# Spreading the query and key rows of the samples by DMA through device memory instead of by TensorE

### What is the reference?

```python
C_new = decay[..., None, None] * C + jnp.einsum('bhs,bhsd,bhse->bhde', w_s, kc, vc)
n_new = decay[..., None] * n + jnp.einsum('bhs,bhsd->bhd', w_s, kc)
num = past_w[..., None] * jnp.einsum('bhtd,bhde->bhte', qs, C) + jnp.einsum('bhts,bhse->bhte', s, vc)
```

### What was edited?

The 32 jobs "kq" on TensorE are gone, and with them their turns in the banks. ScalarE evicts the 8 rows of a head and stores them to a scratch tensor in device memory. GpSimd loads each sample's row (2 KB) from there onto all 128 partitions, with two row buffers in turn (`spread`), and VectorE reads them in SBUF. The rows stay in float32, so their split is gone. GpSimd loads the next state for a buffer one sample later: behind the store of sample n it loads state n + 4, where it loaded n + 5.

```diff
@@ GpSimd
-            nc.gpsimd.memset(qk_rows[:, :].bitcast(F32), 0.0).then_inc(rows_zero, 1)
@@
             def store_state(n):
-                wait_taken(pool, JOB["kq", n // NB, n % NB])
+                pool.wait_ge(state_done, n + 1)
                 pool.dma_start(o_Cs[n].rearrange("p (d e) -> p d e", d=DT), cst_c[:, n % STATES, :, :]
                                ).then_inc(c_out[n % STATES], 16)
@@
+            def spread_row(n):
+
+                pool.dma_start(spread[n % 2], dram_rows[n // NB, n % NB:n % NB + 1, :].broadcast_to([P, 2 * HD])
+                               ).then_inc(row_in[n % 2], 16)
+
+            pool.wait_ge(state_out, 16 * 3)
             for h in range(HEADS):
+                pool.wait_ge(row_out, 16 * (h + 1))
+                for b in range(2):
+                    spread_row(h * NB + b)
                 weight_sums(h)
                 for b in range(NB):
                     n = h * NB + b
                     store_state(n)
-                    if n + STATES < HEADS * NB:
-                        load_state(n + STATES)
+                    if b + 2 < NB:
+                        spread_row(n + 2)
+                    if STATES <= n - 1 + STATES < HEADS * NB:
+                        load_state(n - 1 + STATES)
@@ TensorE
-                elif kind == "kq":
-
-                    wait_taken(pe, JOB["qk", h, 0])
-                    ins = nc.tensor.matmul(out[:, 0:2 * HD], sel2[:, b:b + 1].broadcast_to([P, P]), qk_rows[:, :],
-                                           start=True, stop=True)
@@ ScalarE
                 elif kind == "qk":
 
-                    act.wait_ge(job_done, computed(m))
-                    A(qk_rows[0:NB, :], src[0:NB, :], ACT.Copy).then_inc(qk_hi, 1)
+                    if h:
+                        act.wait_ge(row_out, 16 * h)
+                    take(key, qk_rows[:, :], src[0:NB, :], ACT.Copy)
+                    wait_taken(act, m)
+                    act.dma_start(dram_rows[h], qk_rows[:, :]).then_inc(row_out, 16)
@@ VectorE
-            def sample_state(h, b, src, free):
+            def sample_state(h, b):
 
                 n = h * NB + b
                 state = cst_c[:, n % STATES, :, :]
-                q_row, kd_row = src[:, 0:HD], src[:, HD:2 * HD]
+                q_row, kd_row = spread[n % 2][:, 0:HD], spread[n % 2][:, HD:2 * HD]
                 dve.wait_ge(c_scaled, n + 1)
+                dve.wait_ge(row_in[n % 2], 16 * (n // 2 + 1))
@@
-                elif kind == "qk":
-                    done()
-                    dve.wait_ge(qk_hi, h + 1)
-                    V.tensor_tensor(qk_rows[32:32 + NB, :], src[0:NB, :], qk_rows[0:NB, :], ALU.subtract
-                                    ).then_inc(free, 1)
```

More of the change, by code:

```diff
@@ L154 @@
     for _key in AFTER[_i]:
-        JOB[_key] = M_MIX + len(JOB)
+        if _key[0] != "kq":
+            JOB[_key] = M_MIX + len(JOB)
 M_NORM3 = M_MIX + len(JOB)
@@ L226, in build @@
         cst_c = sb("cst_c", [P, STATES, DT, HD])
-        qk_rows = sb("qk_rows", [P, 2 * HD], F32R)
+        row_b = sb("row_b", [P, 2 * HD])
         fm_rows = sb("fm_rows", [P, 2, NP_], F32R)
@@ L275, in build @@
         hb_l = sb("hb_l", [P, KT, T], F32R, mix_stack)
-        row_i = sb("row_i", [HEADS, T], F32, mix_stack)
+        row_iq = sb("row_iq", [NB, T], F32, mix_stack)
+        row_i, qk_rows = row_iq[0:HEADS, :], row_iq[:, 0:2 * HD]
         row_f = sb("row_f", [HEADS, T], F32, mix_stack)
@@ L313, in build @@
         mix_stack.close()
+        spread = [ssq[:, 0:2 * HD], row_b[:, :]]
+        dram_rows = nc.dram_tensor("dram_rows", (HEADS, NB, 2 * HD), F32, kind="Internal").ap()
         n_cs, n_ho = KT * (CONV_W - 1) * NB, KT * (NB + 1)
@@ L398, in build @@
         fm_ready = sem("fm_ready")
-        qk_hi = sem("qk_hi")
+        row_out = sem("row_out")
+        row_in = [sem(f"row_in{i}") for i in range(2)]
+        state_done = sem("state_done")
         c_in = [sem(f"c_in{i}") for i in range(STATES)]
@@ L904, in small_job @@
                 kind, a, b = key
+                if kind == "kq":
+                    return
                 m = JOB[key]
@@ L1285, in small_job @@
                 kind, h, b = key
+                if kind == "kq":
+                    n = h * NB + b
+                    if n == 0:
+                        wait_taken(act, JOB["srow", 0, 0])
+                    act.wait_ge(c_in[n % STATES], 16 * (n // STATES + 1))
+                    A(cst_c[:, n % STATES, :, :], cst_c[:, n % STATES, :, :], ACT.Identity,
+                      scale=rsb[:, h, 1, b:b + 1]).then_inc(c_scaled, 1)
+                    return
                 m = JOB[key]
@@ L1312, in small_job @@
                     act.wait_ge(rows_ready, 1)
-                    act.wait_ge(rows_zero, 2)
+                    act.wait_ge(rows_zero, 1)
                     A(fm_rows[0:HEADS, 0, :], row_f[:, 0:NP_], ACT.Copy).then_inc(fm_hi, 1)
@@ L1841, in sample_state @@
                 V.tensor_tensor_reduce(kd_row, state[:, 1, :], q_row, 1.0, 0.0, ALU.mult, ALU.add,
-                                       sres[:, 1, b:b + 1]).then_inc(free, 1)
+                                       sres[:, 1, b:b + 1]).then_inc(state_done, 1)
             def sample_outputs(h):
-                wait_taken(dve, JOB["kq", h, NB - 1])
+                dve.wait_ge(state_done, NB * (h + 1))
                 link(V.scalar_tensor_tensor(hm[:, :, NP_:T], sres[:, :, :], QSCALE,
@@ L1851, in small_job @@
                 kind, h, b = key
+                if kind == "kq":
+                    sample_state(h, b)
+                    if b == NB - 1:
+                        sample_outputs(h)
+                    return
                 m = JOB[key]
@@ L1921, in small_job @@
                     sample_denominator(h, src, free)
[L1922 to L1926, removed]
             for i, (what, j) in enumerate(MIX):
```

### What did one profiled run look like?

How to read it: one execution, slowest core, us unless ns; L and a number is a source line. 1 busy time by engine, 2 the same in 40 slices (tenths; PEclk the granted TensorE clock), 3 DMA queues, 4 the chain that set the end, 5 groups by cost and what they waited for, 6 DMA issues and landing times.

```text
span 1402.6 us, 28302 instructions
## 1 busy us (share of the span) xinstructions
PE 1377.4 (98%) x11956; PEld 1345.7 (96%) x11956; DVE 663.4 (47%) x1199; ACT 506.7 (36%) x728; POOL 73.8 (5%) x148
## 2 busy tenths in 40 slices
PE   5999999999999999999999999999999999999997
PEld 4999999999999999999898998999999999999997
DVE  4533332233444776672657486645753333333333
ACT  4422222222233777533353435323452222222221
POOL 1000000001000100000112122100010000000000
PEclk9999999999999999999999999999999999999999
DMA  9644555452233223222353443422222222223221
GB/s 369 224 174 172 198 209 182 166 176 87 84 97 131 98 68 99 96 91 76 101 164 112 151 132 132 151 91 91 91 91 90 90 90 90 90 89 95 85 91 62
DMA packets 50765, 174.41 MB, mean 124 GB/s; under 512 B 6736, under 2 KB 8848, under 8 KB 50288
## 3 DMA queue, kind: packets, MB, share of 16 engines
q1 hardware_dynamic: 37008, 124.94, 26.6%
q10 hardware_dynamic: 7632, 28.87, 5.6%
q0 software_dynamic: 6032, 19.25, 4.0%
HBM read 161.28 MB, written 11.75 MB: 123 GB/s over the span
## 4 chain that ended last, share of the span: by engine, by line
PE 93%; DVE 4%; DMA 1%; ACT 1%; issue 1%; SPq 0%; DVEq 0%; ACTq 0%
PE big L634 50%; PE big L641 25%; PE big L652 6%; PE bank L669 2%; PE bank L944 1%; PE bank L953 1%; PE big L726 1%; PE bank L912 1%; PE bank L959 1%; PE big L746 1%; DMA adaw<-w_ada 1%; DVE xn_l L1516 1%; PE bank L977 1%; PE bank L931 0%; PE bank L685 0%
## 5 line engine op out<-in xcount | busy, mean ns | idle before, releaser
L1429 DVE TENSOR_TENSOR w_l<-raw,w_h 128x1024 fp32r<-128x1024 f32 (+1 forms) x217 | 260.8, 1204 | 383.5 <-ACT w_h L1018 381.1
L634 PE MATMUL big<-xn_h,w_h 128*128 128x260 f32 x2096 | 424.1, 283 | 0.4 <-ACT rg_u L1351 0.4
L634 PE MATMUL big<-xn_l,w_h 128*128 128x260 f32 x2096 | 422.3, 283 | 0.0
L634 PEld LDWEIGHTS big<-xn_h,w_h 128*128 128x128 f32 x2096 | 323.3, 188 | 4.9 <-issue 3.6
L634 PEld LDWEIGHTS big<-xn_l,w_h 128*128 128x128 f32 x2096 | 322.5, 188 | 0.0
L1018 ACT ACTIVATE w_h<-raw 128x1024 fp32r<-128x1024 f32 (+1 forms) x217 | 224.7, 1037 | 255.8 <-PE big L641 234.3
L641 PE MATMUL big<-xn_h,w_l 128*128 128x260 f32 x2096 | 273.2, 283 | 0.0
L641 PEld LDWEIGHTS big<-xn_h,w_l 128*128 128x128 f32 x2096 | 261.2, 188 | 0.0
L634 PE MATMUL big<-hid_h,w_h 128*128 128x260 f32 x564 | 113.3, 282 | 0.0
L634 PE MATMUL big<-hid_l,w_h 128*128 128x260 f32 x564 | 113.1, 282 | 0.0
L634 PEld LDWEIGHTS big<-hid_h,w_h 128*128 128x128 f32 x564 | 86.7, 188 | 0.0
(11 more groups left out here) (383 smaller groups left out, 1634.2 us busy)
## 6 DMA issues: line engine op xcount, KB each, us to landing
raw<-ff_in SPq DMA_DIRECT2D x88, 512.0 KB, 3.5
raw<-w_mix SPq DMA_DIRECT2D x81, 512.0 KB, 3.6
adar<-w_ada ACTq DMA_DIRECT2D x51, 512.0 KB, 5.8
raw<-ff_out SPq DMA_DIRECT2D x32, 512.0 KB, 3.5
adaw<-w_ada SPq DMA_DIRECT2D x17, 512.0 KB, 14.3
cst_c<-st_C POOLq DMA_DIRECT2D x32, 256.0 KB, 4.3
o_Cs<-cst_c POOLq DMA_DIRECT2D x32, 256.0 KB, 3.2
raw<-ff_out SPq DMA_DIRECT2D x16, 384.0 KB, 3.0
```

Source lines behind the costliest of these rows:

```text
L634: nc.tensor.matmul(out[:, hf, 0:HALF], wh[:, w], b[:, k0 + i, hf * HALF:(hf + 1) * HALF], start=first and i == 0 and b is xh, stop=False)
L1429: V.tensor_tensor(w_l[c % RING][:, 0:width], raw[:, c % RING, 0:width], w_h[c % RING][:, 0:width], ALU.subtract).then_inc(w_lo_ready, 1)
```

### How fast was the old version?

| what | value |
|---|---|
| time, median of 3 runs | 1404.12 us (1403.85 to 1404.47) |
| profiled execution, its own time | 1404.36 us |
| its span | 1402.6 us |
| TensorE matmul busy | 1377.4 us, 98% |
| VectorE busy | 663.4 us, 47% |
| ScalarE busy | 506.7 us, 36% |
| GpSimd busy | 73.8 us, 5% |
| granted TensorE clock, mean | 0.998 |
| mean traffic | 124 GB/s |

### What was predicted before the run?

TensorE was taken to bound the kernel where the change acts. From 1404.1 us, 7.8 us for the matmuls taken out less a 2.5 us stall in the last head gave 5.3 us gained: 1398.8 us, range 1396.0 to 1402.8 us.

### Did it help?

Run time went up by 0.51%.

The changed kernel takes 1411.37 us (median of 6 runs, 1410.22 to 1413.42) against 1404.38 us for the kernel before on the same chip. The ratio is 1.0051, with a 95% interval of 1.0041 to 1.0061: it is 7.0 us slower. The forecast was 1398.8 us, so it missed by 12.6 us and on the wrong side.

What follows compares the result with a forecast made beforehand.

Steps and rivals of the forecast that it cites:

- TensorE bounds this stretch: From 860 to 900 us TensorE is busy for all 40 us at full clock, its products alone forming the chain.
- the 32 matmuls are worth 7.8 us: Taking the 32 spreads on line 977 off TensorE saves 0.24 us each, 7.8 us for the four heads.
- the floor: Time of the kernel before less the matmuls taken out: 1404.1 - 7.8 = 1396.3 us.
- the round trip of the rows: With two row buffers, two samples take some 5 us (0.5 + 0.5 + about 4), where VectorE needed 3.6 us.
- the end of a head 3 to 4 us later: The last four states of a head end 3 to 4 us later because of the row loads.
- the stall in the last head: TensorE's first product with the mLSTM output waits about 2.5 us for VectorE's weight split; the slack was 2.6 us.
- for heads 0 to 2 nothing on TensorE waits for them closely: In the first three heads the later last states cause no TensorE stall; only the last head has one.
- way to the slower side: Row loads of 7 to 8 us delay weight splits, 3 us stalls a head, 1408 us; chance of slower 0.10.

### Why was the prediction wrong?

**The main cause.** With two row buffers, the load of a row is issued only after the sample two before it has ended and its state's store has been issued. Its latency, 4.4 us median for one buffer and 5.7 us for the other, then stands inside VectorE's in-order stream, which also splits the weights that TensorE needs next: VectorE waited 28.6 us for rows, and TensorE 11.2 us for VectorE and ScalarE, where it had waited for no one before. With six row buffers in place of two, and the same bytes on the same queue, the kernel took 1396.12 us instead of 1411.37 us. That 15.25 us is the whole loss against the kernel without the 32 matmuls: with no row loads at all it took 1396.41 us.

**Right: TensorE bounds this stretch and the 32 matmuls are worth 7.8 us.** The forecast read 0.24 us each from the chain, not the 416 ns of the single records, and put the floor at 1396.3 us. With the row loads out of the way, by six buffers or by leaving them out, the kernel took 1396.12 and 1396.41 us.

**Wrong: the round trip of the rows.** The forecast gave two samples "some 5 us", as 0.5 + 0.5 + about 4. Two things failed in that term. It left out the sample itself: the buffer comes free only after VectorE's four operations, 1.8 us more. And it took one landing time, about 4 us, for every row load. (The 4.0 us came from a view that mixes loads and stores; the state loads alone had a median of 4.3 us, the stores 3.2 us.) In the last head of the changed kernel, samples of one buffer start 9.4 and then 6.65 us apart. In the second interval the row load lands in 3.91 us, and from the end of one sample to the start of the next it is 4.8 us, as forecast; with the sample's own 1.8 us this makes 6.65 us. In the first interval the row load takes 6.65 us. On GpSimd's queue it was issued at 881.45 us, behind a store, the other buffer's row load, a state load and another store, all issued within the 2.3 us before it. Only one transfer, a store, was issued there in the 4 us before the quick one.

The forecast made the end of a head 3 to 4 us later. From the third sample to the last, the heads took 5.3, 6.6, 5.6 and 6.3 us longer than in the kernel before. In the last head a further 2.4 us was there already, from the stalls of the earlier heads. So its last sum came at 896.70 us instead of 888.15 us, 8.6 us later.

**Wrong in size: the stall in the last head.** The place was right: the first product with the mLSTM output waits for its weight split, which comes after the last sample. The forecast was 2.5 us; the wait was 5.0 us. The split ended 8.5 us later than before and TensorE arrived 1.0 us later, and the slack between them had been 2.6 us.

**Wrong: "for heads 0 to 2 nothing on TensorE waits for them closely".** The forecast looked at the weight splits only. In the third head TensorE waited 4.5 us at a transpose of v, for a bank that ScalarE had yet to empty (the eviction to ktok). ScalarE empties it in its own order, behind the high part of the gated mLSTM output (hb_h), and that waited 5.7 us for VectorE, which was late by the samples. The waits of the changed kernel from 836 to 843 us:

```profile
ACT hb_h L1038 <- DVE hm L1973: 5.7, 1, 5.7
...
PE bank L949 <- ACT ktok L1266: 4.5, 1, 4.5
...
DVE cst_c L1854 <- DMA row_b<-dram_rows: 1.6, 1, 1.6
```

In the first two heads there were waits of 0.2 and 1.6 us for the low part of the weights. That is 6.2 us in heads for which the forecast had none. Its way to the slower side had row loads of 7 to 8 us holding up weight splits in every head, 1408 us, at a chance of 0.10. That is nearest to what happened, but medians of 4.4 and 5.7 us were enough for it, and the largest wait of these heads came through ScalarE.

**Left out: the clock.** Within the two long waits the granted clock fell to half, 1.2 GHz, and it stayed there when TensorE went on. In the third head, where TensorE stood for 4.5 us until 841.82 us, this is the windows view of the changed kernel (stretch in us; length; busy us of TensorE, its weight loads, VectorE, ScalarE and GpSimd; granted clock; DMA share; GB/s):

```profile
838.00:841.00 3.00, 0.00 (x0) 0.00 (x0) 2.51 (x7) 0.35 (x1) 2.14 (x4) 0.77 0.40 147
841.00:843.00 2.00, 1.18 (x6) 1.18 (x7) 1.65 (x4) 2.00 (x4) 0.00 (x0) 0.50 0.88 221
843.00:845.00 2.00, 2.00 (x11) 2.00 (x11) 2.00 (x6) 0.69 (x2) 0.00 (x0) 0.50 0.78 310
845.00:847.00 2.00, 2.00 (x13) 2.00 (x13) 1.30 (x3) 1.43 (x3) 0.00 (x0) 0.64 0.42 61
847.00:849.00 2.00, 2.00 (x19) 2.00 (x18) 0.99 (x7) 1.97 (x3) 0.00 (x0) 1.00 0.51 201
...
894.00:898.00 4.00, 0.00 (x0) 0.00 (x0) 3.01 (x8) 0.00 (x0) 0.12 (x1) 0.95 0.19 74
898.00:900.00 2.00, 1.81 (x8) 1.81 (x9) 1.30 (x3) 1.22 (x2) 2.00 (x4) 0.50 0.52 139
```

The last two lines are the end of the 5.0 us wait and what came behind it. At half clock TensorE starts 11 matmuls in 2 us, at full clock 19. The price is read from the chain of the changed kernel:

```profile
841.82 1.12 PE bank L949 x4
842.94 5.46 PE big L650 x32
848.40 1.91 PE big L657 x16
```

The 32 matmuls take 5.46 us where such a group takes 3.85 us, and the four transposes 1.12 us where eight take 0.87 us at full clock. Together this is 1.6 + 0.7 us. After the 5.0 us wait, 48 matmuls took 7.29 us instead of 5.75 us, 1.5 us more.

**The sum.** Waits 5.0 + 4.5 + 1.7 = 11.2 us, slow clock 1.6 + 0.7 + 1.5 = 3.8 us, together 15.0 us. The trace that these come from took 1412.29 us, and that of the kernel with six row buffers 1396.05 us, 16.2 us less. Of the 1.2 us that the sum lacks, 0.7 us lie before 660 us, ahead of the samples. Some 0.5 us lie behind the two short waits, where 16 matmuls took 2.18 us instead of 1.92 us each time, although the granted clock stayed at 1.00.

**What was not the cause.** The added traffic as such: with six buffers it is all there, and the time is the floor. The later state loads: alone on the kernel before they gave 1404.32 us against 1404.49 us. The state loads ahead of the rows in the queue: without 27 of them the changed kernel still took 1409.18 us, so they are worth 2.2 us of the 15.25 us. Whether the stores of states ahead of the rows lengthen the landing was not run.

What stays open is why the second row load of a pair takes longer than the first (medians of 5.7 and 4.4 us by buffer, and 5.6 and 4.2 us without the state loads). It is issued behind the first row load and the second store of the pair, which would explain it, but no run took these apart.

### What carries over to other kernels?

When a transfer replaces a computation, work out the period of a buffer from release to release: the wait for the consumer, the issue of everything before it in the issuing engine's stream, the landing, and the consumer's own time. Divide by the number of buffers and compare with the consumer's pace. Here the period was 6.65 to 9.4 us and a sample takes 1.8 us, which by this estimate calls for four to six buffers. Only two and six were run: two gave +7.0 us, six gave -8.4 us against the kernel before. And when an in-order engine is delayed, follow every stream that waits for it: the 4.5 us wait came by way of ScalarE.

The Trainium skill has a rule for this in "DMA: Bandwidth & Descriptors", section "Rules for kernel authors": issue a DMA early and wait on its semaphore late. The runs agree with it: earlier issue alone, by six buffers in place of two, took 1396.12 us instead of 1411.37 us.

### What did the runs show of the hardware?

- In the changed kernel, a load that puts one 2 KB row on all 128 partitions landed in 3.9 to 8.0 us, medians 4.4 and 5.7 us by buffer, on a queue shared with 256 KB stores and loads (medians 3.2 and 4.5 us in the same stretch). The Trainium skill, "DMA: Bandwidth & Descriptors", section "Anatomy of one DMA — SWDGE (gpsimd) path", fits 2.0 us plus the bytes at 436 GB/s for such a load, which is an estimate of 2.6 us for 256 KB. No row load of this case was that quick (the least was 3.7 us, in the kernel without the state loads); on a queue as full as this the measured landing is the number to use.
- VectorE's four operations on a state cost nearly the same with the rows in SBUF as in PSUM: 484, 479, 426 and 425 ns (medians, buffer in ssq) against 480, 475, 429 and 428 ns.
- Around a wait of 1.6 us the granted clock of TensorE stayed at 1.00. The waits of 4.5 and 5.0 us were each followed by a stretch at half clock, which cost 2.3 and 1.5 us on top of them. In the kernel without the later state loads, the waits of 3.7 and 4.0 us were followed by half clock too (0.51 from 840 to 842 us, 0.50 from 895 to 897 us).
